# Twelve slots for 256 KB weight casts in iterations 0 and 1, casts placed by a queue model, and another order of a block

## The diff under test

- The 256 KB units get six further slots, used for casts alone: four in the second LRU buffer (free until the LRU results of iteration 1 are written) and two in the upper half of the merge buffer (free from the last transpose of the first input until the merge of tile 0). The two writers wait for these slots to be given back.
- All casts are placed by a model of the queue (10 us for a 1 MB unit, 2.7 us for a 256 KB unit, in order of first use, issued up to 8 us ahead) in place of fixed times.
- The mask and the two group-norm vectors are read with the input, ahead of the casts.
- Within a block, the products mr and ml now stand ahead of g, the score product of the next block ahead of mr, and the LRU gate product gl and the transpose of the gated retention after pr and pl. In iteration 2 the output of subtiles 0 and 1 stands ahead of the V projection.
- Input normalisation steps stand some us later, and the expected bank holding times are new numbers.
- Some semaphores are shared, with new counts.

```diff
@@ -63,20 +63,18 @@
 def input_norm(p, m, s, at):
     p.put(at, "x_ld", m, s)
     p.put(at + 6.0, "a_st", m, s)
-    p.put(at + 9.5, "a_n", m, s)
-    p.put(at + 11.0, "a_b", m, s)
-    p.put(at + 14.0, "a_c", m, s)
-    p.put(at + 16.5, "a_t", m, s)
-    p.put(at + 16.6, "a_sv", m, s)
+    p.put(at + 12.5, "a_n", m, s)
+    p.put(at + 14.2, "a_b", m, s)
+    p.put(at + 18.0, "a_c", m, s)
+    p.put(at + 20.5, "a_t", m, s)
+    p.put(at + 20.6, "a_sv", m, s)
 
 
 def first_norm(p):
 
     for n, step in enumerate((("x_ld", 0, 0), ("k_ld", 0, K_VEC), ("k_ld", 0, 0), ("x_ld", 0, 1), ("k_ld", 0, 1), ("x_ld", 0, 2),
-                              ("x_ld", 0, 3), ("r_ld", 0), ("k_ld", 0, K_SMALL))):
+                              ("x_ld", 0, 3), ("r_ld", 0), ("k_ld", 0, K_SMALL), ("k_ld", 0, K_MASK), ("k_ld", 0, 4), ("k_ld", 0, 5))):
         p.put(-40.0 + 0.1 * n, *step)
-    for n, at in ((K_MASK, 14.0), (4, 22.0), (5, 24.0)):
-        p.put(at, "k_ld", 0, n)
     for s in range(NS):
         at = -27.0 + 3.4 * s
         p.put(at, "a_st", 0, s)
...
@@ -167,22 +165,26 @@
         p.put(t0 + (24.0 if cur else 5.0), "rett", i - 1)
         gates(p, i - 1, 7)
         branch_gate(p, i - 1, 7)
-    for n in range(12 if cur else 0):
+    for n in range(8 if cur else 0):
         if i == 0 and n < 3:
             for s in ((0, 1), (2,), (3,))[n]:
                 turn_h(p, 0, s)
-        if n < 8:
-            project_qk(p, i, n // 4, n % 4)
-        else:
-            project_v(p, i, 0, n - 8)
+        project_qk(p, i, n // 4, n % 4)
         if i == 1 and n == 1:
             turn_ret(p, 0, 7)
         if i < PE_MACROS and n >= 4:
-            turn_qk(p, i, (n - 4) // 4, n % 4)
+            turn_qk(p, i, 0, n - 4)
+    if i == 2:
+        output(p, y, 0)
+        output(p, y, 1)
+    for s in range(NS if cur else 0):
+        project_v(p, i, 0, s)
+        if i < PE_MACROS:
+            turn_qk(p, i, 1, s)
     for s in range(NS):
         if cur:
             project_v(p, i, 1, s)
-        if out:
+        if out and (i != 2 or s >= 2):
             output(p, y, s)
     if cur:
         scores(p, i, 0)
...
@@ -201,14 +203,14 @@
         p.put(te + 0.1, "state", i, j)
         if j:
             gates(p, i, j - 1)
+        if j < 7:
+            scores(p, i, j + 1)
     if old:
         te = p.pe(ITEM_US, "mr", e, j)
         p.put(te + 0.1, "t_mr", e, j)
+        te = p.pe(ITEM_US, "ml", e, j)
+        p.put(te + 0.1, "t_ml", e, j)
     if cur:
-        if j < 7:
-            scores(p, i, j + 1)
-        if i == 0 and j:
-            turn_ret(p, 0, j - 1)
         te = p.pe(ITEM_US, "g", i, j)
         p.put(te + 1.2, "t_g", i, j)
         te = p.pe(0.9, "o", i, j)
...
@@ -216,18 +218,17 @@
         p.put(te + 0.15, "o_st", i, j)
         p.put(te + 5.6, "o_n", i, j)
         p.put(te + 6.6, "o_b", i, j)
-        p.put(te + 9.5, "r_sv", i, j)
-    if old:
-        te = p.pe(ITEM_US, "ml", e, j)
-        p.put(te + 0.1, "t_ml", e, j)
-    if cur and j:
-        branch_gate(p, i, j - 1)
+        p.put(te + 9.6, "r_sv", i, j)
     if old:
         te = p.pe(ITEM_US, "pr", e, j)
         p.put(te + 0.1, "er", e, j)
         te = p.pe(ITEM_US, "pl", e, j)
         p.put(te + 0.1, "el", e, j)
         p.put(te + 1.0, "em", e, j)
+    if cur and j:
+        branch_gate(p, i, j - 1)
+        if i == 0:
+            turn_ret(p, 0, j - 1)
 
 
 def make_plan(nm):
...
@@ -243,7 +244,7 @@
         for j in range(8):
             block(p, i, nm, j)
             if i + 1 < min(nm, PE_MACROS) and j in H_TURNS:
-                input_norm(p, i + 1, H_TURNS.index(j), p.now - 19.0)
+                input_norm(p, i + 1, H_TURNS.index(j), p.now - 20.0)
                 turn_h(p, i + 1, H_TURNS.index(j))
         if i + 1 < nm and i + 1 >= PE_MACROS:
             for s, at in enumerate((0.07, 0.36, 0.55, 0.72)):
...
@@ -273,8 +274,32 @@
 
 
 SLOTS = {"t": N_T, "s": N_S}
-FIRST_CASTS = {"t": -26.0, "s": -7.0}
+FIRST_CAST_AT = -26.0
+CAST_LEAD_US = 8.0
+CAST_US = {"t": 10.0, "s": 2.7}
+
+X_LRU, X_MRG, N_S_ALL = 6, 10, 12
 Slot = collections.namedtuple("Slot", "slot before casts loads")
+
+
+def place_casts(p, due):
+
+
+    clock, kept = FIRST_CAST_AT, {}
+    while due:
+        def ready(c):
+            left, old, use = due[c]
+            if (c[0], old) in due:
+                return float("inf")
+            return min(max(left, kept.get((c[0], old), left)), use - 4.0) if old is not None else left
+        clock = max(clock, min(ready(c) for c in due))
+        c = min((c for c in due if ready(c) <= clock), key=lambda c: due[c][2])
+        at = max(ready(c), clock - CAST_LEAD_US)
+        use = due.pop(c)[2]
+        clock += CAST_US[c[0]]
+        p.put(at, "cast", *c)
+        p.put(max(at + 0.5, min(clock + 2.0, use + 0.5)), "keep", *c)
+        kept[c] = max(at + 0.5, min(clock + 2.0, use + 0.5)) + 5.0
 
 
 def with_loads(p):
...
@@ -290,36 +315,37 @@
     slots = {}
     rings = {r: sorted((u for u in first if u[0] == r), key=lambda u: first[u][0] - (W_EARLY_US if u[1] in (U_W0, U_W1) and u[0] == "t" and u[2] == 0 else 0.0))
              for r in "ts"}
-    seen, kept = set(), {}
+    at_of = {t: at for at, n, t in p.steps}
+    free_at = at_of["ht", 0, 3] + 2.0
+    opens = [FIRST_CAST_AT] * 4 + [free_at] * 2
+    shuts = [at_of["lru", 1, 2 * k] for k in range(4)] + [at_of["em", 0, 2 * k] for k in (2, 3)]
+    seen, casts_due = set(), {}
     for r, units in rings.items():
-        held, casts, loads = [None] * SLOTS[r], [0] * SLOTS[r], [0] * SLOTS[r]
+        n = SLOTS[r] + len(shuts) * (r == "s")
+        held, casts, loads = [None] * n, [0] * n, [0] * n
         slots[r] = []
         for j, u in enumerate(units):
-            sl = min(range(SLOTS[r]), key=lambda k: -1e9 + k if held[k] is None else last[units[held[k]]][0])
+            ends = last[u][0] + ITEM_US
+            fresh = u[:2] not in seen
+            sl = min((k for k in range(len(held)) if k < SLOTS[r] or (fresh and opens[k - SLOTS[r]] < first[u][0] - 20.0 and ends + 3.0 < shuts[k - SLOTS[r]])),
+                     key=lambda k: (-1e9 if held[k] is None else last[units[held[k]]][0], -k))
             old = held[sl]
-            fresh = u[:2] not in seen
             seen.add(u[:2])
             held[sl] = j
             casts[sl] += fresh
             loads[sl] += not fresh
             slots[r].append(Slot(sl, old, casts[sl], loads[sl]))
-            if old is not None:
-                at = last[units[old]][0] + ITEM_US + 0.05
-                if r == "t" and not fresh:
-                    at = max(at, first[u][0] - T_AHEAD_US)
-                if fresh:
-                    at = max(at, min(kept.get((r, old), at) + 6.0, first[u][0] - 6.0))
+            left = last[units[old]][0] + ITEM_US + 0.05 if old is not None else opens[sl - SLOTS[r]] if sl >= SLOTS[r] else FIRST_CAST_AT
+            if fresh:
+                casts_due[r, j] = (left, old, first[u][0])
             else:
-                at = FIRST_CASTS[r] + 0.1 * j
-            p.put(at, "cast" if fresh else "load", r, j)
-            if fresh:
-                kept[r, j] = max(at + 0.5, min(first[u][0] + 0.5, at + 14.0))
-                p.put(kept[r, j], "keep", r, j)
+                p.put(max(left, first[u][0] - T_AHEAD_US) if r == "t" else left, "load", r, j)
+    place_casts(p, casts_due)
     return p.order(), rings, slots, {u: last[u][1] for u in last}, bank_table(p)
 
 
-HOLD_US = {"qk": 5.0, "v": 8.0, "y": 4.5, "xl": 7.6, "sc": 4.0, "kv": 3.5, "a": 2.6, "i": 2.6, "mr": 5.8, "g": 8.3, "o": 5.4,
-           "ml": 6.7, "gl": 5.4, "pr": 6.3, "pl": 5.9, "ht0": 2.2, "ht1": 2.2, "qt": 2.2, "rt": 2.2}
+HOLD_US = {"qk": 7.0, "v": 8.0, "y": 4.5, "xl": 8.6, "sc": 5.0, "kv": 4.4, "a": 3.2, "i": 3.2, "mr": 6.2, "g": 8.0, "o": 5.4,
+           "ml": 5.2, "gl": 5.1, "pr": 5.6, "pl": 4.6, "ht0": 2.2, "ht1": 2.2, "qt": 2.2, "rt": 2.2}
 
 
 def bank_table(p):
...
@@ -477,6 +501,8 @@
 
             old = slots[r][j].before
             if old is None:
+                if r == "s" and slots[r][j].slot >= X_MRG:
+                    q.wait_ge(h_mm, 8)
                 return
             q.wait_ge(*pe_through(last_use[rings[r][old]]))
             if old in fresh[r]:
...
@@ -495,14 +521,27 @@
             q.wait_ge(w_kept[r][slots[r][j].slot], 16 * slots[r][j].casts)
 
         def slot_of(r, j):
-            return (ring_t if r == "t" else ring_s)[slots[r][j].slot]
+            sl = slots[r][j].slot
+            if r == "t":
+                return ring_t[sl][:]
+            if sl < X_LRU:
+                return ring_s[sl][:]
+            of, n = (lruT[1], sl - X_LRU) if sl < X_MRG else (mrg, sl - X_MRG + 2)
+            return of[:, 2 * n:2 * n + 2, :].rearrange("p a b -> p (a b)")
+
+        def slot_given_back(q, sl):
+
+            for j in [j for j in range(len(rings["s"])) if slots["s"][j].slot == sl][-1:]:
+                q.wait_ge(*pe_through(last_use[rings["s"][j]]))
+                if j in fresh["s"]:
```

(61 more changed lines are left out.)

## The program it belongs to

```python
h = layer_norm(x, ln_in_g, ln_in_b)
proj = h @ w_in[0]                    # 1024 x 7168
q, k, v, g_ret, x_lru, g_lru, m_ret, m_lru = jnp.split(proj, offsets, axis=-1)
ret = chunk_retention(rotary(q), rotary(k), v)        # 4 heads, chunks of 64, carried state
ret = head_group_norm(ret, ret_gn_g, ret_gn_b)
ret_branch = (silu(g_ret) * ret) @ w_ret_proj
xc = causal_depthwise_conv(x_lru, conv_w, conv_b)     # 4 taps
hl = rg_lru(xc, w_a, b_a, w_x, b_x, lam)              # gated linear recurrence along the sequence
lru_branch = (silu(g_lru) * hl) @ w_lru_proj
merged = sigmoid(m_ret + b0) * ret_branch + sigmoid(m_lru + b1) * lru_branch
out = layer_norm(2 ** 0.25 * h + merged @ w_out, ln_out_g, ln_out_b)
```

## Where the time went without the edit

| | before |
|---|---|
| three runs, us | 2652.79, 2643.81, 2651.48; median 2651.48 |
| the profiled execution, us | 2642.55, span of the slowest core 2641.0 |
| spans of the 8 cores, us | 2618.4 to 2641.0, granted clock 0.971 to 0.976 |
| busy share of the span | PE 92%, DVE 79%, POOL 71%, ACT 65% |
| PE busy in the first six stretches of 66 us | 34.94, 26.65, 39.66, 54.35, 53.17, 56.40 |
| DMA share in the same stretches | 0.97, 0.80, 0.62, 0.51, 0.90, 0.84 |
| granted clock in the same stretches | 1.00, 0.62, 0.81, 0.94, 0.86, 0.92 |
| longest pieces of the chain, us | cast of a 256 KB unit 45.42 (from 26.40), mask load 24.90 (from 72.25) |

### Its profile

How to read it: one execution, slowest core, us unless ns; L and a number is a source line. 1 busy time by engine, 2 the same in 40 slices (tenths; PEclk the granted TensorE clock), 3 DMA queues, 4 the chain that set the end, 5 groups by cost and what they waited for, 6 DMA issues and landing times.

```text
span 2641.0 us, 47262 instructions; the slowest of 8 cores (2618.4 to 2641.0 us)
## 1 busy us (share of the span) xinstructions
PE 2426.0 (92%) x11680; PEld 1130.2 (43%) x11680; DVE 2091.9 (79%) x3350; ACT 1727.6 (65%) x2360; POOL 1862.7 (71%) x1939
## 2 busy tenths in 40 slices
PE   5468887999999999999999999999999999999987
PEld 2123333444444444444444444444444444444433
DVE  5374665979889797888979797998979798897763
ACT  3386662857768486776858586785858577684841
POOL 6265556777777777777777777777777777777653
PEclk9689898999999999999999999999999999999999
DMA  9865987686877769687676867777686868776564
GB/s 210 199 162 115 231 212 204 208 242 203 264 208 209 242 192 258 189 266 213 224 214 200 260 209 245 212 253 214 204 241 202 246 204 270 208 232 189 176 175 151
DMA packets 377368, 564.98 MB, mean 214 GB/s; under 512 B 204048, under 2 KB 219408, under 8 KB 359696
## 3 DMA queue, kind: packets, MB, share of 16 engines
q1 hardware_dynamic: 368752, 540.43, 68.0%
q0 software_dynamic: 8352, 21.53, 5.4%
HBM read 434.48 MB, written 103.81 MB: 204 GB/s over the span
## 4 chain that ended last, share of the span: by engine, by line
PE 48%; DVE 11%; DMA 11%; POOL 10%; issue 10%; ACT 7%; SPq 2%; DVEq 0%; POOLq 0%; ACTq 0%
PE pb L610 8%; PE pb L719 8%; PE pb L602 7%; PE pb L710 4%; PE pb L703 4%; PE pb L672 4%; PE pb L693 4%; PE pb L666 3%; DMA rs<-wss 3%; POOL xb L1081 3%; DMA rs<-ws 3%; PE pb L687 3%; DVE xc L999 3%; PE pb L618 2%; POOL ta L1143 2%
## 5 line engine op out<-in xcount | busy, mean ns | idle before, releaser
L999 DVE SCALAR_TENSOR_TENSOR xc<-pb,dq,xc 128x511 f32<-128x511 f32 (+2 forms) x384 | 285.9, 745 | 36.5 <-ACT xc L801 6.7
L1158 POOL TENSOR_TENSOR mrg<-ob 128x512 bf16<-128x512 f32 x128 | 252.6, 1974 | 41.5 <-DVE ob L1029 41.3
L693 PE MATMUL pb<-hT,rs 128*128 128x512 bf16 x1024 | 243.4, 381 | 32.9 <-ACT ti L817 22.5
L988 DVE SCALAR_TENSOR_TENSOR rA<-rA,grs,gB 128x256 f32<-128x256 f32 x256 | 270.2, 1095 | 2.9 <-POOL grs L1106 2.7
L618 PE MATMUL pb<-rt,hT 128*128 128x512 bf16 x1024 | 254.1, 393 | 10.9 <-DMA rt<-wt 10.9
L687 PE MATMUL pb<-hT,rs 128*128 128x512 bf16 x1024 | 245.1, 383 | 17.2 <-DMA rs<-ws 13.9
L703 PE MATMUL pb<-retT,rs 128*128 128x512 bf16 x1024 | 245.3, 383 | 11.3 <-DMA rs<-ws 11.3
L710 PE MATMUL pb<-lruT,rs 128*128 128x512 bf16 x1024 | 246.0, 384 | 8.8 <-POOL lruT L1152 7.7
L610 PE MATMUL pb<-rt,hT 128*128 128x512 bf16 x1024 | 235.1, 383 | 16.8 <-DMA rt<-wts 16.0
L1115 POOL TENSOR_TENSOR rB<-rA,ob 128x512 bf16<-128x512 f32 x128 | 165.2, 1291 | 119.9 <-DVE rA L988 118.7
L672 PE MATMUL pb<-hT,rs 128*128 128x512 bf16 x1024 | 243.2, 380 | 4.7 <-DMA rs<-wss 4.7
(11 more groups left out here) (118 smaller groups left out, 5362.4 us busy)
## 6 DMA issues: line engine op xcount, KB each, us to landing
rs<-wss SPq DMA_DIRECT2D x720, 256.0 KB, 4.0
rt<-wts SPq DMA_DIRECT2D x120, 1024.0 KB, 7.0
ob<-hscr SPq DMA_DIRECT2D x64, 512.0 KB, 7.0
out<-ob SPq DMA_DIRECT2D x64, 512.0 KB, 3.1
xb<-x SPq DMA_DIRECT2D x60, 512.0 KB, 4.8
hscr<-xb SPq DMA_DIRECT2D x60, 512.0 KB, 3.3
rscr<-rB SPq DMA_DIRECT2D x120, 128.0 KB, 3.3
rs<-ws POOLq DMA_DIRECT2D x48, 256.0 KB, 6.7
```

Of the source, the lines that this page charges most:

```text
L693: i = e.matmul(to, w[:, kc * 128:(kc + 1) * 128], hT[m % 3][:, kc, :], start=(kc == 0), stop=(kc == 7))
L988: i = e.scalar_tensor_tensor(part, part, grs[p][:, hl:hl + 1], gB[:, hp * 512 + hl * 256:hp * 512 + (hl + 1) * 256], ALU.mult, ALU.add)
L999: e.scalar_tensor_tensor(xc[p][:, n:512], x[:, 0:512 - n], Q(w, c), xc[p][:, n:512], ALU.mult, ALU.add).then_inc(d_cv, 1)
```

## Timing with the edit

The edit saved 0.62% of the run time.

The changed kernel takes 2637.53 us (median of 14 runs, 2626.27 at the lowest) where the kernel before takes 2652.14. The ratio, which leaves disturbed runs out, is 0.9938, with a 95% interval of 0.9923 to 0.9953. That is 16.4 us of 2652 (14.6 by the medians): a real gain, and a third of the 48 us that were forecast.

What follows compares the result with a forecast made beforehand. The prediction took TensorE to bound the steady part, with start-up waiting on mask, casts and GpSimd and partly DMA-bound. Terms 44 + 5 + 15 = 64 at best, taken as 48, gave 2603 us, 8 in 10 between 2570 and 2642.

Steps and rivals of the forecast that it cites:

- start-up terms: First 396 us: removed waits for mask, 256 KB casts and retention transpose, 44 us, plus an estimated 5 us from the clock.
- steady part: After start-up: the LRU merge gate's 30.4 us wait for ScalarE mostly removed by new place and bank table; 15 us net.
- The 256 KB casts: Start-up: six more slots let casts be issued before old tiles are free, giving 12 of 25 us of TensorE's waits.
- the DMA-bound part is only reordered: Start-up: the casts' bytes stay, so the stretch bound by DMA changes only in order; no size of its own.
- The mask: Start-up: reading the mask with the input removes TensorE's 14.3 us wait for the mask product; counted at 14 us.
- The wait before the retention transposes: Start-up: transposing gated retention behind gate and merge products gives GpSimd more time, saving 18 of 38.7 us.
- The slower end: New block order and bank table add 0.3 us waits in 128 blocks, start stays cast-bound: 2680 us; slower has chance 0.08.
- The clock: Start-up: granted clock, 0.62 between 66 and 132 us, should give a few us back; 5 us, an estimate.

## Review

### Why the prediction was right in its direction and wrong in its size

The forecast was a gain of 48 us, to 2603. The kernel gained 16.4 by the ratio of 0.9938, and 14.6 in the medians (2652.14 to 2637.53). The forecast counted 49 us in the start-up terms and 15 in the steady part, 64 in all, and took 16 off because removed waits partly come back. In the profiles (mean of the eight cores) the start-up as far as the end of iteration 2 gave 2.3 us and iterations 3 to 14 gave 6.6. The main cause of the difference: the early casts lengthened iteration 0 by about as much as they shortened the next two, because they and their saves went ahead of the input of tile 1. With the old casts put back into the changed kernel, iteration 0 took 170.8 us and not 185.1, iterations 1 and 2 together 355.7 and not 338.2, and the mean span was 2622.0 against 2621.2 us. Most of the gain that stays comes from elsewhere, from normalisation steps planned 3 to 4 us later: put into the kernel before, with the mask read early, they took iterations 3 to 14 from 1814.5 to 1803.9 us, and that kernel reached a ratio of 0.9907 without the new casts.

1. The 256 KB casts, forecast to give 12 us of 25 us of waits. In iteration 1 the waits for casts did go, 26.8 us in the mean of the cores, but 11.4 us of waiting for VectorE to empty a bank and 13.9 for saved weights to be read back came in. Against the old casts put back, the new ones are worth 8.7 us there and 8.8 in iteration 2. The failed step is "the DMA-bound part is only reordered", which counted no cost in iteration 0. The reordering cost 14.3 us there.

   With the new casts 14 casts of 256 KB, and not 8, were issued before tile 1's input had landed, and it landed at 124.3 us and not at 110.4. Two engines that walk their list in order stood behind transfers. VectorE stood 26.6 us for that input, with GpSimd's retention product behind it. GpSimd stood 21.3 us at a cast whose slot was not saved yet, with the convolution cast that TensorE needed behind it. The second is not new as such: in the kernel before, GpSimd stood 32.6 us at such a cast, and TensorE's wait for the mask outlasted it. The plan's model of the casts counts 5 us for a save, and on the profiled core the saves issued between 59 and 121 us took 5.7 to 28.6.

   Loading tile 1's input near the start took iteration 0 from 185.1 to 173.0 us; placing four casts about 20 us later too, to 163.5. So 21.6 us of iteration 0 were the cost of where transfers stood in the lists. Bytes were not the limit: up to the end of iteration 0 these kernels moved 42.4, 42.6 and 42.0 MB. Nor was it the length of a single save: saves issued between 60 and 126 us took 16.7 us in the median (mean of the cores) in the changed kernel, 22.5 and 22.2 in the two faster ones, and 21.3 in the kernel before. The same pattern shows in iteration 1: VectorE waited 31.0 us for tile 2's input, and 2.6 with the old casts. What loading that input early would bring was not tried, nor were the old casts with tile 1's input loaded early, nor the six further slots without the new placement of the casts.

   The Trainium skill says why casts and saves could not keep out of each other's way (DMA: Bandwidth & Descriptors, "Issuing engines are not separate DMA queues"): transfers run on the same 16 DMA engines and interleave, whichever engine started them. The trace fits that, since casts are issued by GpSimd and saves by SyncE, and one group of four saves took 17.7 us during the burst and 2.2 after. It does not part this from the saves' own queue, in which they landed one behind another.

2. The mask, forecast at 14 us. Its wait went, and 3.4 us came of it, measured with mask and normalisation alone on the kernel before. The step that failed took a wait's length for its worth: 10.5 us more of waiting for 1 MB casts and 6.3 for a blocked convolution cast took its place. The forecast also read the mask load as standing behind casts. It was issued by SyncE at 72.25 us, behind six saves of 256 KB that were each issued as their cast had landed, and landed at 97.14, 0.2 us after the last of them. With mask and group-norm vectors read ahead of the weights, TensorE's first Q product came 3.0 us later in that run, and 3.5 later with the whole change; what held it was not traced.

3. The wait before the retention transposes, forecast to fall by 18 of 38.7 us. In the mean of the cores it fell from 40.3 to 27.7, and all but 6.2 of that was the wait for tile 1's input. But 27.7 us appeared before the transposes of tile 1's input, where there had been 0.2, so the two together rose from 40.5 to 55.4. The step that failed looked at this wait alone: the later normalisation steps of tile 1, part of the same change, made the other. With those steps at their old times the waits before the retention transposes and before the input's were 35.4 and 5.3, and iteration 0 was 5.5 us shorter. With tile 1's input loaded early they were 6.2 and 27.9. With the old block order and bank times and all else changed they were 47.1 and 15.1, 6.8 us more together than with the new, while iteration 0 took only 1.9 us longer. So the move behind the gate and merge products, with the rest of the new order and bank times, was worth about 2 us in iteration 0, beside a late input. What it is worth with the input early and the normalisation at its old times was not tried.

4. The steady part, forecast at 15 us, gave 6.6. The size was off and the reason wrong. The waits of the merge gate for ScalarE, 28.8 us (mean of the cores, iterations 3 to 14), went, and 4.0 came at another product. But with the old block order and the old bank table, and all else changed, the stage took 1801.5 us, no more than the 1807.9 of the full change, and with the later normalisation steps and the early mask on the kernel before 1803.9, a gain of 10.6. So the gain is that of the normalisation steps, at which the forecast never looked. The new order turned ScalarE's waits into waits for weights, 11.9 us before the retention projection, and it lengthened the time outside the waits: 1785.5 us against 1780.8 before, and 1779.7 and 1780.8 in the two kernels with the later normalisation and the old order. The products are the same. Where these 5 us lie within the order was not tested.

5. Iteration 2, forecast at nothing, gave 8.2 us, more than any other stage. The kernel before waited 14.2 us there for a 1 MB tile read back from DRAM, which the SyncE queue issued late, behind saves. With output products ahead of the V products that wait is gone, but with the old casts 8.4 us of waiting took its place and the gain with it. Whether the new order is needed beside the new casts was not tried.

6. The slower end, new bank waits of 0.3 us in each of 128 blocks, did not come. The loss was in the place named as unchanged, the start.

The clock, counted at 5 us, gave little. Between 66 and 132 us the granted clock was 0.71 against 0.62, but over the whole of iteration 0 it was 0.78 against 0.80. TensorE's busy time for the same products fell by 2.3 us in iteration 0 and by 1.2 in iteration 1 and rose by 1.0 in iteration 2; in iteration 0 it scatters by 3.5 us (103.5 to 107.1) among the changed kernel and the five made from it.

### What to carry to other kernels

More slots let transfers be issued early, and whatever stands behind them in a queue or a list comes later. Before issuing early, list what stands behind each transfer in an engine's list, and move the loads that others need soonest ahead of the burst. An issue that has to wait for a buffer belongs behind the short steps that another engine is waiting for. Compare a transfer's time with that in the kernel before, and not only with a quiet stretch of the same kernel. And a wait's length in a stage with several late resources was always more than its worth here (27 us gave 12, 13.9 gave 3.4): ask what would be waited for next.

### What the runs showed of the hardware that was not expected

- In the changed kernel a group of four 256 KB saves from SBUF to DRAM took 2.2 us in the median after the burst and 17.7 while casts ran (the other groups of that time 5.7 and 13.1), at a mean of 229 GB/s over that stretch; a 256 KB cast took 4.7 and 44.4 us. The kernel before, with fewer casts in flight, had saves of 25 to 35 us there. The saves are issued in another queue than the casts, but they also land one behind another in their own.
- With tile 1's input loaded early and four casts placed 20 us later in the plan, the DMA share between 66 and 132 us was 1.01 against 0.94 in the changed kernel and TensorE was busy there for 41.7 us against 25.0. With the input loaded early alone it was 1.03 and 34.6 us. The later casts did not leave the DMA engines idle; they let the engines behind GpSimd work.
